# A delta rule whose key stays undivided: the inverse squared norm goes into the triangle's rows and the solved values

**Profiler page.** One profiled execution on the slowest core, in us unless ns is written; L12 is line 12 of the kernel. 1 busy time (PEld: TensorE's weight loads), 2 busy tenths in 40 slices (PEclk: granted clock), 3 DMA queues, 4 the chain that ended last, 5 costly groups with the idle time before them and its releaser, 6 DMA issues.

```text
span 2810.9 us, 57536 instructions
## 1 busy us (share of the span) xinstructions
PE 2748.7 (98%) x25170; PEld 2225.7 (79%) x25170; DVE 1742.8 (62%) x2941; ACT 1110.4 (40%) x1871; POOL 0.2 (0%) x4
## 2 busy tenths in 40 slices
PE   8999999999999999999999999999999999999998
PEld 6877787777878787878787878777888788888876
DVE  5477776757666566685766666857575655444335
ACT  4344443344433342553333424633433344332225
POOL 0000000000000000000000000000000000000000
PEclk9999999999999999999999999999999999999999
DMA  6554544453233233442333233523232234333332
GB/s 197 149 168 113 167 118 132 120 169 109 81 101 101 86 98 96 150 145 87 104 96 98 83 103 128 159 76 110 87 105 84 88 115 157 98 97 97 95 101 75
DMA packets 376197, 319.13 MB, mean 114 GB/s; under 512 B 48747, under 2 KB 328460, under 8 KB 375948
## 3 DMA queue, kind: packets, MB, share of 16 engines
q1 hardware_dynamic: 372272, 312.63, 36.5%
q10 hardware_dynamic: 3676, 2.84, 0.4%
HBM read 277.65 MB, written 38.14 MB: 112 GB/s over the span
## 4 chain that ended last, share of the span: by engine, by line
PE 73%; DVE 3%; ACT 2%; DMA 1%; issue 1%; SPq 0%; ACTq 0%
PE ps L824 13%; PE ps L828 12%; PE ps L827 12%; PE ps L866 9%; PE ps L869 8%; PE ps L870 8%; PE ps L709 1%; DMA wraw_f<-in_w_gate 1%; PE ps L684 1%; PE ps L621 1%; PE ps L765 1%; PE ps L837 1%; PE ps L757 1%; PE ps L627 1%; PE ps L613 1%
## 5 line engine op out<-in xcount | busy, mean ns | idle before, releaser
L1300 DVE TENSOR_TENSOR w_lo<-wraw_f,w_hi 128x1024 fp32r<-128x1024 f32 x408 | 498.0, 1221 | 357.3 <-ACT w_hi L986 356.4
L986 ACT ACTIVATE w_hi<-wraw_f 128x1024 fp32r<-128x1024 f32 x408 | 430.2, 1054 | 624.2 <-PE ps L824 505.9
L824 PE MATMUL ps<-w_hi,h_hi 128*128 128x512 f32 x1280 | 518.4, 405 | 10.8 <-DVE act_lo L1642 10.0
L828 PE MATMUL ps<-w_hi,h_lo 128*128 128x512 f32 x1280 | 501.8, 392 | 0.0
L827 PE MATMUL ps<-w_lo,h_hi 128*128 128x512 f32 x1280 | 501.6, 392 | 0.0
L866 PE MATMUL ps<-act_hi,w_hi 128*128 128x512 f32 x1024 | 408.4, 399 | 1.5 <-DVE w_lo L1300 1.4
L869 PE MATMUL ps<-act_lo,w_hi 128*128 128x512 f32 x1024 | 399.2, 390 | 0.0
L870 PE MATMUL ps<-act_hi,w_lo 128*128 128x512 f32 x1024 | 398.9, 390 | 0.0
L824 PEld LDWEIGHTS ps<-w_hi,h_hi 128*128 128x128 f32 x1280 | 241.7, 189 | 67.8 <-issue 16.9
L828 PEld LDWEIGHTS ps<-w_hi,h_lo 128*128 128x128 f32 x1280 | 241.7, 189 | 53.0
L827 PEld LDWEIGHTS ps<-w_lo,h_hi 128*128 128x128 f32 x1280 | 242.0, 189 | 46.0 <-issue 0.3
(11 more groups left out here) (227 smaller groups left out, 3939.2 us busy)
## 6 DMA issues: line engine op xcount, KB each, us to landing
wraw_f<-in_w_ff_up SPq DMA_DIRECT2D x256, 256.0 KB, 3.3
wraw_f<-in_w_ff_down SPq DMA_DIRECT2D x128, 512.0 KB, 3.8
wraw_f<-in_w_in SPq DMA_DIRECT2D x80, 512.0 KB, 4.4
zT<-tmp SPq DMA_DIRECT2D x80, 256.0 KB, 2.1
wraw_f<-in_w_out SPq DMA_DIRECT2D x32, 512.0 KB, 4.1
wraw_f<-in_w_gate SPq DMA_DIRECT2D x32, 512.0 KB, 4.5
zs<-zT SPq DMA_DIRECT2D x16, 896.0 KB, 6.5
h_lo<-mixT SPq DMA_DIRECT2D x4, 2048.0 KB, 8.0
```

What stands on the lines that cost most here:

```text
L824: mm = T.matmul(ps[:, j, :], ah, wh, start=(first and k == 0), stop=False)
L828: mm = T.matmul(ps[:, j, :], al, wh, start=False, stop=(final and k == 1))
L986: S.activation(w_hi[:, n % 2, :], raw[:, n % 4, :], ACT.Copy).then_inc(w_hi_done, 1)
L1300: V.tensor_tensor(w_lo[:, n % 2, :], raw[:, n % 4, :], w_hi[:, n % 2, :].bitcast(F32), ALU.subtract).then_inc(w_lo_done, 1)
```

**Starting point.**

| | before |
|---|---|
| time, median of 3 runs | 2807.51 us (2806.45 to 2814.2) |
| the profiled execution's own time | 2812.94 us |
| its span | 2810.9 us |
| TensorE matmuls busy | 2748.7 us (98%) |
| VectorE busy | 1742.8 us (62%) |
| ScalarE busy | 1110.4 us (40%) |
| granted TensorE clock, mean | 0.99 |

**Reference program.**

```python
kk = (k * k_k).reshape(B, S, H, N)
kk = kk / jnp.maximum(jnp.linalg.norm(kk, axis=-1, keepdims=True), 1e-12)
k = k * (1.0 + (a - 1.0) * k_a)
...
def step(state, inp):
    r_t, w_t, k_t, v_t, kk_t, a_t = inp
    sa = jnp.einsum('bhvk,bhk->bhv', state, -kk_t)
    state = (state * w_t[:, :, None, :]
             + sa[..., None] * (kk_t * a_t)[:, :, None, :]
             + v_t[..., None] * k_t[:, :, None, :])
    y = jnp.einsum('bhvk,bhk->bhv', state, r_t)
    return state, y
```

**Patch.** The key is left as k times k_k. The sum of its squares is taken on TensorE in the same step as the gate, into another bank (M2); VectorE takes its maximum with 1e-24 and inverts it, with no root. The spread and the product with the key are left out. The inverse is multiplied into the rows of the diagonal blocks of the triangle (`init`), into their corner (`corner`, new), and into `sa` as it is read from PSUM. One step fewer is placed (27), and both lists of places are new.

```diff
-MIX_STEPS = 28
+MIX_STEPS = 27
...
-BESIDE_PROJ = (5, 6, 6, 6, 6, 6, 8, 9, 12, 15, 17, 19, 19, 21, 24, 26, 27, 29, 30, 31, 32, 33, 34, 34, 34, 35, 37, 37, 37, 39, 39,
+BESIDE_PROJ = (5, 7, 7, 7, 7, 10, 10, 12, 15, 17, 18, 19, 20, 22, 24, 26, 27, 28, 29, 30, 31, 31, 31, 32, 32, 35, 36, 36, 38, 38, 39,
...
-BESIDE_FIN = (0, 1, 2, 4, 4, 4, 6, 6, 8, 9, 10, 12, 13, 15, 19, 23, 24, 26, 29, 31, 33, 35, 36, 37, 37, 38, 39, 39, 40, 40, 41, 46,
+BESIDE_FIN = (0, 2, 2, 3, 4, 5, 6, 6, 7, 8, 11, 12, 13, 14, 19, 20, 22, 28, 29, 31, 33, 35, 35, 38, 38, 39, 40, 40, 40, 40, 41, 44,
...
                     mm.then_inc(mix_pe.mark("gate"), 1)
-                    yield
-
-                    after(mix_act, "sw")
                     after(mix_act, "kk_sq")
                     for f in range(PAIRS):
-                        mm = T.matmul(ps[:, M3, 2 * f:2 * f + 2], four(T1)[:, f, :], ones[:, 0:P:HD], start=True, stop=True)
+                        mm = T.matmul(ps[:, M2, 2 * f:2 * f + 2], four(T1)[:, f, :], ones[:, 0:P:HD], start=True, stop=True)
                     mm.then_inc(mix_pe.mark("norm"), 1)
                     yield
                     yield
-
-                    after(mix_act, "kk_wide")
-                    for f in range(PAIRS):
-                        mm = T.transpose(ps[:, M3, f * P:(f + 1) * P], alpha_t[:, f * P:(f + 1) * P], ident)
-                    mm.then_inc(mix_pe.mark("spread"), 1)
                     yield
                     yield
...
-                        if step == 2:
-                            after(mix_pe, "norm")
-                            S.activation(knorm[:, :], ps[:, M3, 0:HEADS], ACT.Sqrt).then_inc(mix_act.mark("nrm"), 1)
                         if step == 3:
-                            after(mix_dve, "kk_inv")
-                            S.activation(alpha_t[:, :].rearrange("p (h d) -> p h d", h=HEADS), over(knorm[:, :], HD), ACT.Copy).then_inc(
-                                mix_act.mark("kk_wide"), 1)
...
-                        V.tensor_copy(sa[tok64(c), :].rearrange("p (f a v) -> p a f v", a=2, v=HD),
-                                      ps[tok64(c), M2:M2 + 2, 0:PAIRS * HD].rearrange("p a (f v) -> p a f v", f=PAIRS)).then_inc(mix_dve.mark(f"sa{c}"), 1)
+                        key = knorm[tok64(c), :].rearrange("p (f a) -> p a f", a=2).unsqueeze(3).broadcast_to([CH, 2, PAIRS, HD])
+                        V.tensor_tensor(sa[tok64(c), :].rearrange("p (f a v) -> p a f v", a=2, v=HD),
+                                        ps[tok64(c), M2:M2 + 2, 0:PAIRS * HD].rearrange("p a (f v) -> p a f v", f=PAIRS), key,
+                                        ALU.mult).then_inc(mix_dve.mark(f"sa{c}"), 1)
...
-                            after(mix_act, "nrm")
-                            V.tensor_scalar(knorm[:, :], knorm[:, :], 1e-12, None, ALU.max).then_inc(mix_dve.mark("kk_max"), 1)
+                            after(mix_pe, "norm")
+                            V.tensor_scalar(knorm[:, :], ps[:, M2, 0:HEADS], 1e-24, None, ALU.max).then_inc(mix_dve.mark("kk_max"), 1)
...
                         if step == 4:
-                            after(mix_pe, "spread")
-                            V.tensor_tensor(work[:, KK, :], work[:, KK, :], ps[:, M3, :], ALU.mult).then_inc(mix_dve.mark("kk"), 1)
...
-                                o = V.tensor_copy(xx[sub32(i), 1, :, :].rearrange("p (a f) t -> p f a t", a=2),
-                                                  bm[sub32(i), :, 0, at:at + SUB].rearrange("p (f a) t -> p f a t", a=2))
+                                o = V.tensor_tensor(xx[sub32(i), 1, :, :].rearrange("p (a f) t -> p f a t", a=2),
+                                                    bm[sub32(i), :, 0, at:at + SUB].rearrange("p (f a) t -> p f a t", a=2),
+                                                    over(knorm[sub32(i), :], SUB).rearrange("p (f a) t -> p f a t", a=2), ALU.mult)
...
+                        if step == 8:
+                            own("init")
+                            V.tensor_tensor(bm[:, :, 0, SUB:], bm[:, :, 0, SUB:], over(knorm[:, :], SUB), ALU.mult).then_inc(mix_dve.mark("corner"), 1)
+                            logits(0)
```

More of the change, by code:

```diff
@@ L133 @@
 PROJ_DVE = [f"{s}{f}" for f in range(RWT) for s in ("first", "diff", "zs", "keep")]
-MIX_PE = (["lora", "gate", "norm", "spread", "bonus", "beta", "alpha", "kappa"] + upto("score", 4) + ["av", "att0", "mz0", "mz1", "att1",
+MIX_PE = (["lora", "gate", "norm", "bonus", "beta", "alpha", "kappa"] + upto("score", 4) + ["av", "att0", "mz0", "mz1", "att1",
            "mz2", "mz3", "mz4", "q", "b", "pv", "uw",
            "sa0", "grow0", "sa1", "grow1", "y_in", "y", "out"])
-MIX_ACT = ["tanh", "sig_g", "kk_sq", "sw", "av", "nrm", "kk_wide", "p_inc", "p_inv", "p_exc", "gate", "beta_t", "avt",
+MIX_ACT = ["tanh", "sig_g", "kk_sq", "sw", "av", "p_inc", "p_inv", "p_exc", "gate", "beta_t", "avt",
            "exp0", "esink0", "exp1", "esink1", "att", "y_rms"]
@@ L142 @@
 level_of = lambda l: [f"{s}{l}" for s in ("z", "up", "m")]
-MIX_DVE = (["kk_raw", "cum", "ascale", "kk_max", "kk_inv", "cumx", "kmod", "v_t", "kk", "kka", "alpha", "beta", "rk", "kappa", "ends", "rho", "yb", "alpha_t", "kappa_t"]
-           + upto("mask", 4) + ["init", "up0", "m0"] + logits_of(0) + level_of(1) + ["v_turn"] + level_of(2) + probs_of(0) + level_of(3) + logits_of(1)
+MIX_DVE = (["kk_raw", "cum", "ascale", "kk_max", "kk_inv", "cumx", "kmod", "kka", "v_t", "alpha", "beta", "rk", "kappa", "ends", "rho", "yb", "alpha_t", "kappa_t"]
+           + upto("mask", 4) + ["init", "up0", "m0", "corner"] + logits_of(0) + level_of(1) + ["v_turn"] + level_of(2) + probs_of(0) + level_of(3) + logits_of(1)
            + level_of(4) + [f"z{LEVELS}", "inv_t", "inv", "xt64", "q"] + probs_of(1)
            + ["b", "wT", "sa0", "grow0", "state0", "sa1", "grow1", "state1", "y_sum", "y_mean", "y", "y_sq", "y_var", "y_inv", "y_norm", "rw", "rw_yb", "rw_gate"])
-MIX_STEPS = 28
+MIX_STEPS = 27
 def per_group(step, tail):
@@ L448, in mix @@
                     for step in range(MIX_STEPS):
-                        if step == 14 and t < TILES - 1:
+                        if step == 13 and t < TILES - 1:
                             sp.wait_ge(*mix_pe.done(t, "att1"))
                             load_qkv(t + 1)
-                        if step == 9 and t < TILES - 1:
+                        if step == 8 and t < TILES - 1:
                             sp.wait_ge(*mix_pe.done(t, "gate"))
@@ L455, in mix @@
                             load_rw(t + 1)
-                        if step == 19:
+                        if step == 18:
                             sp.wait_ge(*mix_act.done(t, "att"))
                             sp.dma_start(mixT[PAIRS:, :, t * P:(t + 1) * P].rearrange("f p t -> p f t"), attT).then_inc(att_stored, 16)
-                        if step == 23 and t < TILES - 1:
+                        if step == 22 and t < TILES - 1:
                             sp.wait_ge(*mix_pe.done(t, "grow1"))
                             load_v(t + 1)
-                        if step == 27:
+                        if step == 26:
                             sp.wait_ge(*mix_dve.done(t, "rw_gate"))
@@ L1108, in mix @@
                             S.activation(pp[:, 0, :, :], four(SW), ACT.Exp, scale=-DECAY).then_inc(mix_act.mark("p_exc"), 1)
-                        if step == 4:
                             if t:
@@ L1112, in mix @@
                             copy("gate", gate[:, :, :], ps[:, M1, :].rearrange("p (f t) -> p f t", f=PAIRS), "gate")
-                        if step == 6:
+                        if step == 5:
                             copy("beta_t", beta_t[:, :], ps[:, M1, :], "beta")
-                        if step == 9:
+                        if step == 8:
                             copy("avt", avt, ps[:, M0, :], "av")
-                        if step in (10, 13):
-                            exps(step // 13)
-                        if step == 17:
+                        if step in (9, 12):
+                            exps(step // 12)
+                        if step == 16:
                             copy("att", attT.rearrange("p j (i t) -> p i j t", i=P // SUB),
                                  ps[:, M0:M0 + P // SUB, 0:P].rearrange("p i (j t) -> p i j t", j=PAIRS), "pv")
-                        if step == 24:
+                        if step == 23:
                             after(mix_dve, "y_var")
@@ L1435, in mix @@
                             o.then_inc(mix_dve.mark("ascale"), 1)
-                        if step == 3:
-                            after(mix_act, "nrm")
-                            V.tensor_scalar(knorm[:, :], knorm[:, :], 1e-12, None, ALU.max).then_inc(mix_dve.mark("kk_max"), 1)
+                            after(mix_pe, "norm")
+                            V.tensor_scalar(knorm[:, :], ps[:, M2, 0:HEADS], 1e-24, None, ALU.max).then_inc(mix_dve.mark("kk_max"), 1)
                             own("kk_max")
```

(59 more changed lines are left out.)

**Effect.** Run time went down by 1.6%.

The changed kernel takes 2764.52 us (median) where the kernel before takes 2806.98 us beside it: a ratio of 0.9844, 95% interval 0.9822 to 0.9866, so 42 us or 1.6% less. One of the changed kernel's four executions took 9451.42 us, at a granted clock of 1.0 and for a reason that no trace shows; the other three took 2764.17 to 2764.61 us, and the ratio is theirs.

A forecast was written before the change was run, and what follows sets the result against it. The prediction took TensorE (98% busy) as the bound: 12.4 us for removed work and waits plus 3 us for later LoRA matmuls made 15.4 us, less some 4 us for new waits, giving 2796 us, between 2788 and 2804.

The forecast's parts named there:

- The forecast's frame: Whole kernel: TensorE, busy 98%, bounds it; removed pieces and waits shorten the span; VectorE and ScalarE count only where TensorE waits.
- The term for the removed work: Mixing of 16 tiles: spread's transposes 7.2 us, wait for the widened norm 4.3, norm's wait for second sigmoid 0.9; 12.4 us saved.
- the term for the places: New places: first LoRA matmuls one slot later save 3 of 7.1 us waited; some 4 us set against for waits elsewhere.
- The rival that was named: Pieces placed ahead of needed VectorE results: TensorE waits some 0.8 us once or twice per tile, 2818 us; chance of slower 0.06.

**Why the prediction was wrong.**

**The main cause.** The kernel became 42 us faster because the shorter chain from the norm to the key and the new places of the small pieces came together; neither gives the larger part alone, and the work that the undivided key takes away is the smaller part. With the undivided key and the places of before it took 2793.85 us against 2809.1 us for the kernel before, 15 us less. Giving that kernel the new places beside the finishing stage took another 22 us (2771.47 us), and those beside the projection another 7 us (2764.52 us); by the ratios to the kernel before that is 44 us in all. The divided key in the new places took 2797.72 us, so the places alone give only 11 us: they pay in full only with the shorter chain. Of the 44 us, then, 15 come from the key alone, 11 from the places alone, and some 17 only from both. With the old key in the new places TensorE waits 22.3 us at the norm, the spread and the bonus matmul behind it, against 5.2 us in the kernel before; with the new key it doesn't wait there at all. Whether other places, made for the old key, would bring more than 11 us was not tried.

**The forecast's frame was right.** TensorE bounds the kernel (98% busy before and after), what leaves it shortens the span, and VectorE's and ScalarE's new and lost work doesn't matter by itself. The multiplied solved values take 689 ns where the copy took 688 ns, and VectorE's whole busy time went from 1742.8 to 1739.1 us.

**The term for the removed work was about right in size, less so in its parts.** The forecast set 12.4 us for the spread, its wait and the norm's wait; the undivided key in the old places measured 15 us. But TensorE's idle time fell by only 1.3 us in that kernel, because other pieces waited instead. Its busy time fell by 17.1 us, where the forecast had 7.2 us for the spread. Part of the rest is the clock: the mean granted clock rose from 0.990 to 0.993, which is about 28 us and 20 us at most lost to half clock in spans of 2810.9 and 2792.5 us (some 4.5 us of each lie behind the last matmul and cost nothing). The clock had no term in the forecast, so that the sum came out near is partly luck. These sums of the clock are estimates from above: over four executions of this kernel the mean clock went from 0.993 to 0.996, some 8 us by the same working, and the times only from 2794.83 to 2793.35 us.

**The step that failed is the term for the places.** The forecast credited them with 3 us and then set 4 us against them for waits they would make elsewhere, a net loss of 1 us. Measured on top of the undivided key they bring 29 us. It looked at one wait that the lists touch, that of the first LoRA matmuls (7.1 us before; after the change 0.3 us, with 4.1 us of new waits of the large matmuls beside the first tile), and for that one its 3 us were about right. It took the rest of the two lists as noise that could only do harm, and it priced the shorter chain by its own length, not by the places that it makes possible. What the two lists of 108 numbers did, between the undivided key in the old places and in the new ones, is readable in the profiles: idle time of TensorE fell from 60.9 to 44.3 us and its busy time from 2731.6 to 2718.1 us.

- *Idle time, 16.6 us.* Pieces now run where TensorE stood waiting for the large work itself. The clearest case is the wait behind the gated embedding's transposes: the large matmul starts 3.5 us behind them in either kernel, but after the change 1.4 us of level matmuls and scores stand in between, and the wait is 1.1 us instead of 2.5 in each of three blocks. Moving just those two pieces one slot on brought the wait of 2.5 us back and cost 5 us. Other pieces no longer come ahead of their inputs: moving one entry back from 2 to 1 brought a wait of 3.1 us back and cost 2.5 us.
- *Busy time, 13.5 us.* A large part of it can be the clock: by the mean granted clock (0.993 and 0.997), less the ends behind the last matmul, half clock costs at most about 15 us in the one and 5 us in the other. What is left, a few us, goes along with the large stream being broken off less often: small pieces stand between two large matmuls at 343 spots of TensorE's order before, 321 with the undivided key in the old places, and 304 after. Neither part was tried by itself; that the breaks cost this time is not shown.

**The clock was at half behind pauses of TensorE, but not behind all of them.** Before the change the granted clock was at 1.2 GHz for 13.6 us behind the waits of tile 0 (0.66 over 20 us), and for 6.8 us each behind those of tiles 3 and 4; after it, the same stretches show 0.91, 1.00 and 1.00. At half clock the large matmuls start 0.43 us apart, at full clock 0.23 us. The Trainium skill, on the page "TensorE: Matmul & The Clock Gate", in the section "Wait — 56ns, not 53.3ns?", gives 426.7 ns and 215.7 ns between starts for 512 columns; the trace agrees at half clock, and at full clock it shows a little more. A wait alone doesn't settle whether the clock falls: the wait of 2.5 us at the embedding's transposes was followed by a mean clock of 0.83 over 10 us in two of three blocks of the kernel before, in all three when its first LoRA matmuls were put one slot later, and in none when the two pieces were moved out of that wait in the changed kernel. The wait of 3.1 us at the first LoRA matmuls of tile 4 was followed by half clock in the kernel before, and not when it was brought back in the changed kernel. Nor does it take small matmuls: after the change the clock halves behind a pause of 2.5 us between two large ones. What tells the two cases apart stays open, and so does how much of the places' 29 us any single entry brings beyond the two that were moved.

**The rival that was named did not come.** The slower outcome (pieces ahead of their VectorE results, 0.8 us once or twice a tile, 2818 us) is close in kind to what the new places do to the *old* key, 22.3 us of waits, though even that kernel took 2797.72 us; the change brought the remedy along with the places.

**What to carry to other kernels.**

When one engine is busy for 98% of the span and the schedule between its large and small pieces is changed with the code, price the schedule by itself: list that engine's idle time and what half clock costs it (here 62 us idle, some 20 of them ahead of the first matmul and behind the last, and at most about 23 us of clock), because that is what a better schedule can win, and it can exceed the work removed. A chain with fewer crossings between engines can be worth more than its own length, as it was here, since pieces can then stand closer together and fill waits of the other work. To tell the two apart, run the new code in the old places and the old code in the new places; how far the sum of the two parts falls short of the whole (26 us of 44 here) shows how far they need each other.

**What the runs showed of the hardware that was not expected.**

Half clock was a larger item than all waits for the spread and the norm (5.2 us): at most about 23 us in the kernel before and 5 us after, in stretches of a few us behind pauses of TensorE, among them pauses of 1.7 to 4 us. The same pause was followed by half clock in one kernel and not in another. On VectorE, multiplying the solved values by the inverse while they are read from PSUM took 689 ns, where only copying them took 688 ns.
